# Taking TensorE's constant products out of a two-layer mixture-of-experts trunk

**Profile.** One profiled execution on the slowest core, in us unless ns is written; L12 is line 12 of the kernel. 1 busy time (PEld: TensorE's weight loads), 2 busy tenths in 40 slices (PEclk: granted clock), 3 DMA queues, 4 the chain that ended last, 5 costly groups with the idle time before them and its releaser, 6 DMA issues.

```text
span 1508.0 us, 18627 instructions
## 1 busy us (share of the span) xinstructions
PE 1389.9 (92%) x5781; PEld 698.5 (46%) x5782; DVE 872.7 (58%) x1476; ACT 481.7 (32%) x763; POOL 392.6 (26%) x590
## 2 busy tenths in 40 slices
PE   5996999999999899999989999999799989998991
PEld 3772543444888533333334433334568843332330
DVE  2447088675342555554537898999953375444553
ACT  3210000000021266666643000011152146665673
POOL 2110000010000166666610000032100036665750
PEclk9998999999999899999999999999999989999995
DMA  9816316764433498999767455546321289999737
GB/s 333 261 61 194 112 42 206 238 198 139 140 140 85 181 324 296 289 316 298 205 189 199 129 155 135 144 109 155 92 94 47 86 316 342 301 367 312 219 77 251
DMA packets 148709, 293.04 MB, mean 194 GB/s; under 512 B 17413, under 2 KB 101473, under 8 KB 140464
## 3 DMA queue, kind: packets, MB, share of 16 engines
q1 hardware_dynamic: 121696, 222.71, 43.9%
q0 software_dynamic: 18736, 55.98, 14.7%
q10 hardware_dynamic: 8224, 13.67, 2.6%
HBM read 243.86 MB, written 48.40 MB: 194 GB/s over the span
## 4 chain that ended last, share of the span: by engine, by line
PE 71%; DVE 16%; DMA 7%; issue 2%; ACT 2%; POOL 1%; DVEq 0%; SPq 0%; ACTq 0%; POOLq 0%
PE bank L1192 20%; PE bank L1275 18%; PE bank L1354 16%; PE bank L1374 7%; DVE R L2042 5%; DMA xsum_scratch<-R,TSUM 3%; DVE WX L1588 3%; PE bank L1484 2%; DVE R L1565 2%; PE bank L1213 1%; DMA R<-xn_scratch,TCUR 1%; PE bank L1142 1%; DMA xsum_scratch<-R,TCUR 1%; PE bank L1155 1%; PE bank L1363 1%
## 5 line engine op out<-in xcount | busy, mean ns | idle before, releaser
L1192 PE MATMUL bank<-HTR,WX 128*128 128x512 f32 x1024 | 451.5, 597 | 0.0
L1192 PEld LDWEIGHTS bank<-HTR,WX 128*128 128x128 f32 x1024 | 192.1, 191 | 239.2 <-issue 238.9
L1354 PE MATMUL bank<-WX,R 128*64 x640 | 283.2, 595 | 4.9 <-ACT R L868 4.9
L1356 PE MATMUL bank<-R 128*64 128x512 f32 x640 | 283.2, 595 | 0.0
L1275 PE MATMUL bank<-WX,R 128*128 128x256 f32 x1024 | 229.2, 383 | 9.3 <-DMA WX<-in_conf_w 7.1
L2042 DVE SCALAR_TENSOR_TENSOR R<-R,PT 128x512 f32<-128x512 f32 (+18 forms) x288 | 231.3, 803 | 10.2
L1275 PEld LDWEIGHTS bank<-WX,R 128*128 128x128 f32 x1024 | 193.4, 191 | 39.4 <-DMA WX<-in_conf_w 7.5
L725 POOL DMA_INDIRECT R<-xn_scratch,TCUR x168 | 188.0, 1119 | 42.9 <-issue 36.4
L1354 PEld LDWEIGHTS bank<-WX,R 128*64 128x64 f32 x640 | 84.4, 137 | 171.5 <-issue 171.5
L1374 PE MATMUL bank<-WX,R 128*64 x320 | 145.7, 598 | 7.3 <-ACT R L890 5.1
L1376 PE MATMUL bank<-R 128*64 128x512 f32 x320 | 145.8, 599 | 0.0
(11 more groups left out here) (246 smaller groups left out, 1286.1 us busy)
## 6 DMA issues: line engine op xcount, KB each, us to landing
WX<-in_ada_w SPq DMA_DIRECT2D x48, 1024.0 KB, 11.7
WX<-in_moe_w_gate SPq DMA_DIRECT2D x32, 1024.0 KB, 7.8
WX<-in_moe_w_up SPq DMA_DIRECT2D x32, 1024.0 KB, 10.5
WX<-in_moe_w_down SPq DMA_DIRECT2D x32, 1024.0 KB, 14.0
WX<-in_conf_w SPq DMA_DIRECT2D x20, 1024.0 KB, 9.9
WX<-glu_scratch SPq DMA_DIRECT2D x64, 260.0 KB, 4.8
WX<-in_hyb_w_in SPq DMA_DIRECT2D x10, 1024.0 KB, 11.8
xsum_scratch<-WX ACTq DMA_DIRECT2D x8, 1024.0 KB, 5.5
```

What stands on the lines that cost most here:

```text
L1192: ins = pe.matmul(dst[:], lhs(k), rhs(k), start=(k == 0), stop=(k == kc - 1))
L1354: pe.matmul(hid[lane[0]], XT[:, k, lane[0]], WXP[:, bass.ds(at, 2), k, :], start=(k == 0), stop=(k == KC - 1))
L1356: ins = pe.matmul(hid[lane[1]], XT[:, k, lane[1]], STILL[:, :, k, :], start=(k == 0), stop=(k == KC - 1))
```

**Timings so far.**

| | before |
|---|---|
| median of 3 runs | 1511.41 us (1510.54 to 1511.88) |
| profiled execution, its own time | 1509.8 us |
| span of the profiled execution | 1508.0 us |
| mean granted TensorE clock | 0.972 |
| TensorE busy | 1389.9 us, 92% of the span |
| VectorE busy | 872.7 us, 58% |
| ScalarE busy | 481.7 us, 32% |
| constant products (L1292) | 74 matmuls, 592 ns median each |

**Reference program.**

```python
for l in range(DEPTH):
    mod = c_act @ ada_w[l] + ada_b[l]
    sh1, sc1, g1, sh2, sc2, g2 = jnp.split(mod, N_MOD, axis=-1)
    h = modulate(rms_norm(x, norm_mix_g[l]), sh1, sc1)
    ...  # y = hybrid_ab(h, ...) in layer 0, conformer_conv(h, ...) in layer 1
    x = x + g1[:, None, :] * y
    h = modulate(rms_norm(x, norm_ffn_g[l]), sh2, sc2)
    x = x + g2[:, None, :] * grouped_moe(h, router_w, router_bias, ...)
return rms_norm(x, final_norm_g)
```

**Change tried.** The helper `keep_warm` and its four uses are removed: 4, 5 and 2 products in each layer's routing, and 15 products between layer 0's experts and layer 1's transposes, 37 products in all. Nothing is put in their place.

```diff
-            def keep_warm(n):
-
-                for _ in range(n):
-                    pe.matmul(M[3][:], ONES[:], ONES[:].unsqueeze(1).broadcast_to([P, HT // P, P]),
-                              start=True, stop=True)
-
             def experts(l, g_last):
 
                 pe.wait_ge(free["D"], emptied(g_last))
-                keep_warm(4)
                 pe.wait_ge(mm_ok, l + 1)
...
                 ins.then_inc(routed, 1)
 
-                keep_warm(5)
                 for n in range(2 * NB):
                     pe.wait_ge(oh_ok, 2 * NB * l + n + 1)
...
                 ins.then_inc(routed, 1)
-                keep_warm(2)
 
                 def gates():
...
             experts(0, GROUPS["wo"] + 15)
 
-            keep_warm(15)
             transposes_by_block()
```

**Forecast.** VectorE's chain of small operations was taken to bound the routings, and returning stored rows the stretch ahead of layer 1. Losses of 2.2 us at layer 1's start and 2.4 us in both routings gave 4.6 us: 1516.0 us, range 1511.5 to 1521.0.

**Effect.** Change in run time: +0.29%.

Without the constant products the kernel takes 1515.57 us (median of 8 runs, 1512.47 to 1517.96) against 1511.24 us before (8 runs, 1506.83 to 1513.78). The ratio is 1.0029, with a 95% interval of 1.0017 to 1.0041: slower by 0.3%, about 4.3 us.

The account below looks back on a forecast made before the run.

Parts of the forecast that it names:

- main term: Both routings: the first tile's gate and up products (L1385) spend about 4 us at half rate, losing 2 us a routing.
- a saving of 2.4 us: Both routings: the first tile's transposes start earlier by an estimated 1.2 us in each.
- losses of 1.0 and 2.2 us: Prefix counts lose 0.5 us in each routing; layer 1's start loses about 2.2 us.
- Its terms for a routing, 2 + 0.5 - 1.2: Per routing: L1385 loses 2 us, prefix counts lose 0.5 us, earlier transposes save 1.2 us; forecast as about 1.2 us net.
- The first tile's products lose 2 us a routing at half clock.: Routings: without the last two constant products, L1385's sixteen matmuls spend about 4 us at half rate, losing 2 us.
- The transposes start 1.2 us earlier in each routing, since they had queued behind the pair.: Routings: first tile's transposes, queued behind the last two constant products, start an estimated 1.2 us earlier without them.
- The prefix counts lose 0.5 us a routing.: Routings: without the constant products, the prefix counts on TensorE lose 0.5 us.
- Layer 1's start loses 2.2 us without the fifteen products.: Layer 1's start: at 1.2 GHz, block transposes stretch about 0.7 us, L1192 products lose about 1.5 us; about 2.2 us stays.
- The way to the other side: Routings: the pair's 3.6 us on the chain come free, clock recovers during transposes; near 1509.5 us; faster by over 0.2%: 0.07.

**Why the total came out as forecast, and which terms did not.**

The kernel became slower by 0.29% (interval 0.17% to 0.41%), and the main cause is shown: in both routings the first tile's gate and up products, sixteen matmuls that take 7.1 us at full clock, start at a granted clock of 0.50 and take 10.00 and 8.70 us. They are on the chain then, and the expert loop behind them passes the delay on. In the kernel before, the two constant products just ahead of that tile's transposes spent that slow stretch, while the gather of the tile's rows was still on its way. Taking out only these two, in both routings, gave the whole loss (1515.7 us against 1512.54 us, ratio 1.0028, interval 1.0013 to 1.0044; the sixteen took 9.50 and 10.17 us). Keeping only those two in each routing, and taking out the other 33, gave the time of before (1513.1 us against 1512.54 us, ratio 1.0003, interval 0.9989 to 1.0018; the sixteen took 7.11 us twice). The mean granted clock does not tell these two apart: it was 0.957 to 0.961 in the runs with only the pair, close to the 0.954 to 0.958 of the kernel after, and 0.967 to 0.972 in the runs with only the pair taken out, close to the 0.971 to 0.976 of the kernel before. What counts is where the clock is low.

The forecast of 4.6 us slower against 4.3 us measured is right in sum, and that is partly luck: its main term was too small, and three others did not come, a saving of 2.4 us and losses of 1.0 and 2.2 us, which cancelled. Its terms for a routing, 2 + 0.5 - 1.2, also make 1.3 us and not 1.2 us.

- *The first tile's products lose 2 us a routing at half clock.* The mechanism was right and the size a little small: 2.9 and 1.6 us in the kernel after, 2.4 and 3.1 us where only the pair was taken out, a mean of 2.5 us. In the kernel after, the granted clock was 0.50 from 529 to 541 us and 1.00 from 541 us on, while these matmuls ran from 535.2 us: 5.8 us at half clock in routing 0, where about 4 us were forecast. In the kernel before, the clock was 0.50 from 528 to 532 us, while the two constant products ran, and 1.00 when the sixteen matmuls started at 533.36 us. The Trainium skill, "TensorE: Matmul & The Clock Gate", Part 1, says that the slow clock is the default state and that activity releases it; the trace agrees, with 0.50 over a stretch where TensorE was busy 0.28 of 3.00 us and 1.00 after it had worked from 532.5 us with one gap of 0.70 us. The same part of the Trainium skill says that one kernel shows different numbers of slow matmuls from run to run; only one execution of each kernel was profiled here, but the two routings of the kernel after, 10.00 and 8.70 us in one execution, differ in the same way.
- *The transposes start 1.2 us earlier in each routing, since they had queued behind the pair.* This failed. They wait for the DMA that gathers the first tile's rows, 5.13 to 5.42 us after the products by quarters begin, with the pair or without it. The pair was in that wait's shadow. The chain of the kernel before had put 3.59 us on it in routing 1, because its end and the gather's landing nearly coincided; a chain names only what ended last. In routing 0 the chain of the kernel before ran through the gather of the second tile's rows, so that an earlier first tile would have gained nothing there in any case. The saving of 2.4 us was none, and the two routings took 4.75 us more from the products by quarters to the expert loop.
- *The prefix counts lose 0.5 us a routing.* This failed too. From their start to the next products (the slots) it was 6.22 us before and 6.12 us after in routing 0, and 6.21 and 6.12 us in routing 1. In routing 0 of the kernel after they end at 518.1 us, while VectorE is busy with operations of its own until 518.3 us, so their slower pace shows nowhere.
- *Layer 1's start loses 2.2 us without the fifteen products.* This failed: it lost nothing. The clock was at 0.50 there as forecast, and three blocks' transposes took 3.72 us. But VectorE's fourth block came later still, TensorE waited 0.29 us for it, and the clock was back at 1.00 before it, so that the products with `conf_w1` ran at 0.44 us a matmul from the first. With only the fifteen taken out, the last down products started 25.2 us ahead of them, against 26.07 us before. The time of that kernel, 1513.41 us against 1512.54 us (ratio 1.0011, interval 0.9996 to 1.0025), does not by itself exclude a small loss elsewhere.

The way to the other side, that the clock recovers during the first tile's transposes, did not come: they last 1.97 us, and the clock rose about 5.8 us after the sixteen matmuls began in routing 0.

**What to carry to other kernels.**

In this kernel a product that nobody reads was worth its place only where three things met: TensorE would idle there anyway, the work right behind it is on the chain or nearly so, and no later wait is long enough to hide that work's slow start. Here 4 of 37 products met them and gave 0.3%; the other 33 filled waits in front of small work that VectorE or a DMA paced, and no gain from them shows. Before crediting the removal of something on the chain, look at when the next wait behind it would have ended, above all a DMA that was issued earlier.

**What the runs showed of the hardware that was not expected.**

The clock also fell in places where nothing had been changed. With only the pair kept, the gather of the second tile's rows in routing 1 took 8.14 us in the profiled execution, and TensorE, which idled 1.32 and 1.31 us on either side of two short transposes (L1361), began the expert loop (L1352) at half clock. That execution took 1515.03 us, above its kernel's median of 1513.1 us. TensorE's timeline and windows:

```profile
1246.07 0.44 PE L1361 MATMUL bank<-IDENT,R 128*128 128x128 f32 x2 [1.32 <-DVE R L1562]
1247.81 1.11 PE L1352 MATMUL bank<-WX,R 128*64 x1 [1.31 <-ACT R L868]
```

```profile
1244.00:1246.00 2.00, 0.76 (x17) 0.61 (x15) 1.38 (x2) 0.81 (x3) 0.18 (x1) 1.00 1.06 410
...
1248.00:1250.00 2.00, 2.00 (x6) 0.58 (x6) 1.38 (x3) 0.99 (x3) 1.03 (x2) 0.50 1.02 418
```

The first seven products of its loop stepped at about 0.85 us instead of 0.42 us, some 3 us lost. The same happened in the profile with only the fifteen taken out (gather 8.41 us), and not in the kernels before and after, where the two idle times of routing 1 were 0.48 and 0.84 us, and 0.47 and 0.93 us. Nor does the length of one gap decide it: idle 2.53 us ahead of layer 0's last down products was followed by half clock in the profile with only the pair taken out, while idle 2.56 us at the same place left the clock at full rate in the four others. With only the pair taken out, the stretch from those down products to the products with `conf_w1` then took 28.35 us, against 26.07 us before, although the fifteen products were in it, and its last blocks were turned at half clock after all (windows of that kernel):

```profile
791.00:793.00 2.00, 1.51 (x8) 1.11 (x9) 1.20 (x3) 0.63 (x3) 0.00 (x0) 0.68 1.10 349
793.00:795.00 2.00, 2.00 (x11) 1.80 (x10) 1.50 (x3) 1.78 (x3) 0.00 (x0) 0.50 1.11 371
```

So the fifteen did not make sure of the clock either. Such cold starts could be one source of the runs' scatter (1506.81 to 1516.17 us for the kernel before over 29 runs); which share of it they make was not measured.
